# Tile 1's scratch in two w_down blocks, loads in another order, 72 small columns, a last row block in three parts

## What was changed

Tile 1's scratch shrinks to blocks 7 and 8: it shares the buffers `AB` with tile 0, and its two `TT` buffers move to rows 18 to 21 of `actT`. Blocks 9 and 10 (residents 13 and 14) are now issued right after weight pair 11, where they were issued after pairs 14 and 18. The w_out blocks and w_down block 0 (residents 0 to 4) are issued after pair 7, where they were spread behind pairs 4, 5 and 7; pairs 4 and 5 wait for the landing of slots 2 and 3, where pair 4 waited for an input block. In the up projection the small rows start at row 12, so 72 columns are multiplied where 84 were; the first 12 columns of `actTs` are set to zero once. The last row block is multiplied in column parts of 512, 256 and 256, where it was two of 512, and its last scalings and stores are divided between VectorE and ScalarE.

```diff
+C3 = NMETA - 4
+NS3 = NSM - C3
...
-        scr = wd_f32(7, 11)
+        scr = wd_f32(7, 9)
         U2 = [scr[:, 0:527], scr[:, 527:1054]]
-        AB2 = [scr[:, 1054:1581], scr[:, 1581:2108]]
-        GC2 = [scr[:, 2108:2620]]
-        TT2 = [scr[:, 2620:3132], scr[:, 3132:3644]]
-        T1SET = dict(U=U2, AB=AB2, GC=GC2, TT=TT2, tag="2", wd=[("wdown", q) for q in range(7, 11)])
+        GC2 = [scr[:, 1054:1566]]
+        tt2 = actT[:, 18:22, :].rearrange("p a b -> p (a b)").bitcast(F32)
+        TT2 = [tt2[:, 0:512], tt2[:, 512:1024]]
+        T1SET = dict(U=U2, AB=AB, GC=GC2, TT=TT2, tag="2",
+                     wd=[("wdown", 7), ("wdown", 8)] + [("actT", k, 0) for k in range(18, 22)])
...
+            e.memset(actTs[:, :, 0:C3], 0.0)
...
-        RES_AFTER = {4: (0, 1), 5: (2, 3), 7: (4,), 14: (13,), 18: (14,)}
+        RES_AFTER = {7: (0, 1, 2, 3, 4), 11: (13, 14)}
...
-        W_AFTER = {0: [("x1", 0)], 1: [("x1", 2)], 2: [("W", 1)], 3: [("xrot", 1)], 4: [("wdown", 5)]}
+        W_AFTER = {0: [("x1", 0)], 1: [("x1", 2)], 2: [("W", 1)], 3: [("xrot", 1)], 4: [("W", 2)], 5: [("W", 3)]}
...
-                    mm_feat(slot, half, aTs, askeys, NSM, TRF[i][:, half * NSM:(half + 1) * NSM], ("TR", i))
+                    mm_feat(slot, half, aTs, askeys, NS3, TRF[i][:, half * NS3:(half + 1) * NS3], ("TR", i), c0=C3)
...
-            for h in range(2):
-                hs_ = slice(h * 512, (h + 1) * 512)
+            parts = ((0, 512), (512, 768), (768, 1024))
+            for p, (c0, c1) in enumerate(parts):
...
+                if p < 2:
+                    P.op("dve", lambda e, cs_=cs_: e.tensor_tensor(out=x[:, cs_], in0=x[:, cs_], in1=gfin_sb[:, cs_],
+                                                                  op=ALU.mult), reads=[kk, ("ss", n + p), "gfin"], writes=[kk])
...
+            rs = rs_all[:, n:n + 1]
+            P.op("act", lambda e: e.activation(out=x[:, 0:512], in_=x[:, 0:512], func=AF.Copy, scale=rs),
+                 reads=[(xk, 0), ("rs", n)], writes=[(xk, 0)])
+            finals.append(P.op("act", lambda e: e.dma_start(out=yp[r0:r0 + 128, 0:512], in_=x[:, 0:512]),
+                               reads=[(xk, 0)], dsem="D_yl0"))
+            P.op("dve", lambda e: e.scalar_tensor_tensor(out=x[:, 768:1024], in0=x[:, 768:1024], scalar=rs,
+                                                         in1=gfin_sb[:, 768:1024], op0=ALU.mult, op1=ALU.mult),
+                 reads=[(xk, 2), ("rs", n), "gfin"], writes=[(xk, 2)])
+            P.op("dve", lambda e: e.tensor_scalar(out=x[:, 512:768], in0=x[:, 512:768], scalar1=rs, scalar2=None, op0=ALU.mult),
+                 reads=[(xk, 1), ("rs", n)], writes=[(xk, 1)])
+            finals.append(P.op("sp", lambda e: e.dma_start(out=yp[r0:r0 + 128, 512:1024], in_=x[:, 512:1024]),
+                               reads=[(xk, 1), (xk, 2)], dsem="D_yl1"))
```

More of the change, by code:

```diff
@@ L22 @@
 NQ = NSM // 4
+C3 = NMETA - 4
+NS3 = NSM - C3
+NQ3 = NS3 // 4
 DFF = 2816
@@ L259, in build_nc @@
         stf_sb = sm([44, NSEQ, 2], [("stf", c) for c in range(44)])
-        X3p = [sm([2, NQ * 6], [("X3N", i), ("X3H", i), "zeros"]).rearrange("p h (q t) -> p h q t", t=6) for i in range(2)]
-        T3p = [sm([2, NQ * 4], [(("T3", i), h) for h in range(2)]).rearrange("p h (q t) -> p h q t", t=4) for i in range(2)]
+        X3p = [sm([2, NQ3 * 6], [("X3N", i), ("X3H", i), "zeros"]).rearrange("p h (q t) -> p h q t", t=6) for i in range(2)]
+        T3p = [sm([2, NQ3 * 4], [(("T3", i), h) for h in range(2)]).rearrange("p h (q t) -> p h q t", t=4) for i in range(2)]
         hs = sm([D], ["hs"], BF16)
@@ L789, in main_u @@
             b = j % 2
-            u, tag, ab = bs["U"][b], bs["tag"], "AB" + bs["tag"]
+            u, tag, ab = bs["U"][b], bs["tag"], "AB"
             dst_a, dk = aT_of(s)
@@ L1032, in rest @@
                         P.op("act", lambda e: e.activation(
-                            out=tp[:, :, 0:2], in_=tsm[:, :, NMETA // 4, 0:2], func=AF.Copy),
+                            out=tp[:, :, 0:2], in_=tsm[:, :, 1, 0:2], func=AF.Copy),
                             reads=[(ktt, 0), (ktt, 1)] + S1T, writes=kh)
@@ L1105, in small_A @@
             P.op("act", lambda e: e.activation(out=x[:, :, :, 2:6],
-                                               in_=TRF[gsm][:, 0:2 * NSM].rearrange("p (h q t) -> p h q t", h=2, t=4),
+                                               in_=TRF[gsm][:, 0:2 * NS3].rearrange("p (h q t) -> p h q t", h=2, t=4),
                                                func=AF.Copy),
@@ L1110, in hist @@
             def hist(e):
-                e.tensor_copy(out=x[:, :, 1:5, 0:2], in_=x[:, :, 0:4, 4:6])
-                return e.tensor_copy(out=x[:, :, 5:NQ, 0:2], in_=stfV[:, :, j, :, :])
+                e.tensor_copy(out=x[:, :, 1:2, 0:2], in_=x[:, :, 0:1, 4:6])
+                return e.tensor_copy(out=x[:, :, 2:NQ3, 0:2], in_=stfV[:, :, j, :, :])
             P.op("pool", hist, reads=[kx, ("stf", cs[0]), ("stf", cs[1]), "zeros"], writes=[kxh])
-            P.op("pool", lambda e: e.tensor_copy(out=stfV[:, :, j, :, :], in_=x[:, :, 5:NQ, 4:6]),
+            P.op("pool", lambda e: e.tensor_copy(out=stfV[:, :, j, :, :], in_=x[:, :, 2:NQ3, 4:6]),
                  reads=[kx, kxh], writes=[("stf", cs[0]), ("stf", cs[1])])
@@ L1139, in small_C @@
                  reads=[(ktt, 1)], writes=[(ktt, 1)])
-            P.op("pool", lambda e: e.tensor_tensor(out=v3(actTs[:, j, :]), in0=t[:, 1], in1=t[:, 0], op=ALU.mult),
+            P.op("pool", lambda e: e.tensor_tensor(out=v3(actTs[:, j, C3:NSM]), in0=t[:, 1], in1=t[:, 0], op=ALU.mult),
                  reads=[(ktt, 0), (ktt, 1)], writes=[("actTs", j)])
@@ L1177, in s4_last, with f @@
             r0 = (s * 4 + i) * 128
-            g = (galloc(), galloc())
+            parts = ((0, 512), (512, 768), (768, 1024))
             n = nctr[0]
-            nctr[0] += 2
-            for h in range(2):
-                hs_ = slice(h * 512, (h + 1) * 512)
-                kk = (xk, h)
-                def f(e, h=h, hs_=hs_):
+            nctr[0] += 3
+            for p, (c0, c1) in enumerate(parts):
+                cs_ = slice(c0, c1)
+                g = galloc()
+                kk = (xk, p)
+                def f(e, g=g, cs_=cs_, w=c1 - c0):
@@ L1186, in f @@
                     for k in ALLK:
-                        ins = e.matmul(G[g[h]][:, :], lhsT=actT[:, k, i * 128:(i + 1) * 128], rhs=w_down_sb[:, k, hs_],
+                        ins = e.matmul(G[g][:, 0:w], lhsT=actT[:, k, i * 128:(i + 1) * 128], rhs=w_down_sb[:, k, cs_],
                                        start=(k == 0), stop=(k == NFF - 1))
                     return ins
[L1190 to L1198, removed]
+                P.op("pe", f, reads=[("actT", k, i) for k in ALLK] + WDOWN_KEYS, writes=[gk(g), gt(g)])
+                P.op("dve", lambda e, g=g, cs_=cs_, w=c1 - c0: e.tensor_tensor(out=x[:, cs_], in0=G[g][:, 0:w], in1=x[:, cs_],
+                                                                              op=ALU.add),
+                     reads=[gk(g), xk], writes=[kk, gt(g)])
@@ new lines, in s4_last @@
+                gdone(g)
+                P.op("act", lambda e, cs_=cs_, p=p: e.activation(out=hb[:, cs_], in_=x[:, cs_], func=AF.Square,
+                                                                 accum_out=ss_all[:, n + p:n + p + 1]),
+                     reads=[kk], writes=[("ss", n + p), hk])
+                if p < 2:
+                    P.op("dve", lambda e, cs_=cs_: e.tensor_tensor(out=x[:, cs_], in0=x[:, cs_], in1=gfin_sb[:, cs_],
+                                                                  op=ALU.mult), reads=[kk, ("ss", n + p), "gfin"], writes=[kk])
@@ L1199, in s4_last @@
+                if p == 0:
                     P.op("dve", lambda e: e.tensor_scalar(out=ss_all[:, n:n + 1], in0=ss_all[:, n:n + 1], scalar1=1.0 / D,
@@ L1201, in s4_last @@
                          reads=[("ss", n)], writes=[("ss", n)])
-            P.op("act", lambda e: e.activation(out=rs_all[:, n:n + 1], in_=ss_all[:, n + 1:n + 2], func=AF.Sqrt,
+                if p == 1:
+                    P.op("dve", lambda e: e.scalar_tensor_tensor(out=ss_all[:, n:n + 1], in0=ss_all[:, n + 1:n + 2],
+                                                                 scalar=1.0 / D, in1=ss_all[:, n:n + 1], op0=ALU.mult,
+                                                                 op1=ALU.add),
+                         reads=[("ss", n), ("ss", n + 1)], writes=[("ss", n)])
@@ L1203, in s4_last @@
+            P.op("act", lambda e: e.activation(out=rs_all[:, n:n + 1], in_=ss_all[:, n + 2:n + 3], func=AF.Sqrt,
                                                scale=1.0 / D, bias=ss_all[:, n:n + 1]),
-                 reads=[("ss", n), ("ss", n + 1)], writes=[("rs", n)])
+                 reads=[("ss", n), ("ss", n + 2)], writes=[("rs", n)])
             norm_recip(n, 128)
[L1206 to L1213, removed]
+            rs = rs_all[:, n:n + 1]
```

(3 more changed lines are left out.)

## The program it belongs to

```python
def _layer(x, prev_pool, prev_conv, prev_ffn, start_pos, ...):
    proj = _rmsnorm(x, norm_mix) @ w_in                  # -> u | gb | gc | v, 512 channels each
    d, new_pool = _multi_scale_pool(u, prev_pool, start_pos)   # trailing means over 2/4/8/16, minus the token
    a = jnp.einsum('btgc,gcd->btgd', d, w_pool).reshape(Bn, T, POOL_W) * pool_scale
    conv, new_conv = _causal_dwconv(gc * v, prev_conv, conv_w)  # 3 taps
    x = x + jnp.concatenate([a, gb * conv], axis=-1) @ w_out
    up = _rmsnorm(x, norm_ffn) @ w_up                    # 1024 -> 2 x 2816
    upc, new_ffn = _causal_dwconv(up, prev_ffn, ffn_conv_w)     # 3 taps
    upc = upc + ffn_conv_b
    val, gate = upc[..., :D_FF], upc[..., D_FF:]
    x = x + (jax.nn.silu(gate) * val) @ w_down           # 2816 -> 1024
    return x, new_pool, new_conv, new_ffn
# xp = 16 meta tokens + prompt (positions 0..15 dropped from the output); xs = samples with given states
# y = _rmsnorm(x, norm_final) for both; the last rows of u, gc*v and up are returned as new states
```

## Baseline

| what | before |
|---|---|
| median time of 3 runs | 712.57 us |
| profiled execution: its own time | 712.33 us |
| its span, slowest core (core 3) | 710.8 us |
| spans of cores 0 to 7 | 709.1, 705.5, 704.8, 710.8, 709.6, 703.8, 704.2, 709.7 us |
| granted TensorE clock, cores 0 to 7 | 0.992, 0.995, 0.995, 0.989, 0.987, 0.995, 0.996, 0.990 |
| busy share, core 3: TensorE, VectorE, ScalarE, GpSimd | 96%, 69%, 49%, 31% |
| chain that ended last: TensorE, DMA, VectorE, issue | 82%, 8%, 4%, 3% |

### One profiled run, no edit

How to read it: one execution, slowest core, us unless ns; L and a number is a source line. 1 busy time by engine, 2 the same in 40 slices (tenths; PEclk the granted TensorE clock), 3 DMA queues, 4 the chain that set the end, 5 groups by cost and what they waited for, 6 DMA issues and landing times.

```text
span 710.8 us, 12652 instructions; the slowest of 8 cores (703.8 to 710.8 us)
## 1 busy us (share of the span) xinstructions
PE 681.1 (96%) x3726; PEld 328.6 (46%) x3726; DVE 490.1 (69%) x838; ACT 347.9 (49%) x817; POOL 216.9 (31%) x414
## 2 busy tenths in 40 slices
PE   6879999979999999999999999999999999999996
PEld 6534444535554444444444444444444444444442
DVE  4585777778883446788778477777776367888624
ACT  4563433667773223877633334666521135666421
POOL 2172201667772000554520000544420002443300
PEclk9999999989999999999999999999999999999999
DMA  8999963798779758999988563999895334960002
GB/s 202 214 155 174 202 147 69 121 160 133 137 128 146 145 167 164 175 193 198 175 151 142 199 148 51 188 167 164 144 157 96 119 105 85 157 117 0 4 30 89
DMA packets 40469, 98.01 MB, mean 138 GB/s; under 512 B 17086, under 2 KB 17470, under 8 KB 40402
## 3 DMA queue, kind: packets, MB, share of 16 engines
q0 software_dynamic: 18288, 66.59, 58.1%
q1 hardware_dynamic: 21970, 30.35, 14.3%
q10 hardware_dynamic: 144, 0.26, 0.1%
HBM read 150.36 MB, written 10.01 MB: 226 GB/s over the span
## 4 chain that ended last, share of the span: by engine, by line
PE 82%; DMA 8%; DVE 4%; issue 3%; ACT 1%; POOL 0%; DVEq 0%; SPq 0%; ACTq 0%; POOLq 0%
PE G L611 51%; PE G L945 13%; PE G L944 13%; DMA wslot<-w_str 4%; DMA w_down_sb<-w_str 2%; PE TR L611 2%; PE G L1187 1%; DMA x1b<-xp 1%; DVE w_down_sb L806 1%; DMA w_down_sb<-xp 1%; PE TR L567 1%; PE G L899 1%; PE G L898 1%; DVE aT L571 0%; DVE x1b L907 0%
## 5 line engine op out<-in xcount | busy, mean ns | idle before, releaser
L1013 ACT ACTIVATE arena<-G,cst_sb 128x512 f32<-128x512 f32 x176 | 135.4, 776 | 84.9 <-PE G L611 83.6
L611 PE MATMUL G<-aT,wslot 128*128 128x512 bf16 x736 | 165.8, 383 | 1.2 <-DVE arena L1051 0.9
L1042 DVE SCALAR_TENSOR_TENSOR arena<-G,cst_sb,arena 128x512 f32<-128x512 f32 x176 | 124.0, 747 | 44.3 <-ACT Esave L1018 42.8
L611 PE MATMUL G<-aT,sm_arena 128*128 128x512 bf16 x672 | 146.8, 379 | 0.3
L1051 DVE SCALAR_TENSOR_TENSOR arena<-G,cst_sb,arena 128x512 f32<-128x512 f32 x176 | 125.5, 744 | 4.6
L944 PE MATMUL G<-w_down_sb,actT 128*128 128x512 bf16 x330 | 125.1, 379 | 0.0
L945 PE MATMUL G<-w_down_sb,actT 128*128 128x512 bf16 x330 | 125.1, 379 | 0.0
L1022 POOL TENSOR_TENSOR actT<-arena 128x512 bf16<-128x512 f32 x88 | 95.5, 1085 | 74.1 <-ACT arena L1020 56.2
L611 PEld LDWEIGHTS G<-aT,wslot 128*128 128x128 bf16 x736 | 71.1, 99 | 85.2 <-issue 5.3
L611 PEld LDWEIGHTS G<-aT,sm_arena 128*128 128x128 bf16 x672 | 65.5, 98 | 79.3 <-issue 1.2
L496 ACT ACTIVATE hbuf<-x1b 128x1024 bf16<-128x1024 f32 x29 | 30.6, 1057 | 134.8 <-DVE x1b L907 113.2
(11 more groups left out here) (176 smaller groups left out, 763.3 us busy)
## 6 DMA issues: line engine op xcount, KB each, us to landing
wslot<-w_str POOLq DMA_DIRECT2D x58, 512.0 KB, 7.4
sm_arena<-w_str POOLq DMA_DIRECT2D x50, 512.0 KB, 7.4
x1b<-xp SPq DMA_DIRECT2D x13, 512.0 KB, 4.4
yp<-x1b SPq DMA_DIRECT2D x12, 512.0 KB, 2.8
w_down_sb<-w_down POOLq DMA_DIRECT2D x11, 512.0 KB, 10.2
xrot<-xp SPq DMA_DIRECT2D x10, 512.0 KB, 6.2
w_down_sb<-w_str POOLq DMA_DIRECT2D x4, 512.0 KB, 21.1
w_out_sb<-w_out POOLq DMA_DIRECT2D x4, 512.0 KB, 17.6
```

The costliest lines, as they stand in the source:

```text
L611: ins = e.matmul(out_ap, lhsT=wslot[slot][:, k, half * 128:(half + 1) * 128], rhs=rhsT[:, k, c0:c0 + ncols], start=(k == 0), stop=(k == nk ...
L1013: P.op("act", lambda e, tp=tp, g=g, c=c, h=h: e.activation(out=tp[:, h, 2:514], in_=G[g][:, :], func=AF.Identity, scale=cc(C_FW + 3 * c), ...
L1042: P.op("dve", lambda e, g=g, c=c, h=h: e.scalar_tensor_tensor(out=tp[:, h, 1:513], in0=G[g][:, :], scalar=cc(C_FW + 3 * c + 1), in1=tp[:, ...
```

## Measured

The kernel now needs 0.54% less time.

The changed kernel takes 709.41 us (median), the kernel before 712.25 us beside it; the ratio is 0.9946 with a 95% interval of 0.992 to 0.9972. That is 3.9 us of 712.25 (1 less the ratio), a small gain clear of the noise; the ratio, unlike the two medians, leaves out executions in which one die ran at a lower clock. The profiled execution took 708.75 us, with a span of 707.2 us on its slowest core, which is now core 0; core 3, the slowest of the profile before, is now the fastest.

The account below looks back on a forecast made before the run. The prediction took the slowest core to set the time and TensorE to be the engine that must not stop. Savings of about 10 us, less 1.5 us coming back, gave 704 us, 8.5 us under before, range 699 to 709 us.

Parts of the forecast that it names:

- The two blocks leave the busy stretch: Tile 0's up projection: w_down blocks 9 and 10 issued earlier save 3.5 us of TensorE wait and 2.5 us of clock.
- Up-projection weights ahead of w_out: First loads: weights going ahead of w_out shrink the 3.1 us wait for a temporary slot, counted as 1.5 us.
- 72 columns: Small rows of the up projection: 72 columns for 84 cut 352 small matmuls from 38 to perhaps 33 ns, 1.5 us.
- The end: Last row block: add, square and two scalings become narrower and run on two engines, saving 1.2 us.
- 1.5 us to come back as waits of VectorE or of the next weights: Of the about 10 us saved, 1.5 us was expected to return as waits of VectorE or the next weights.
- The way in which it could have ended slower: First 80 us: tile 1's inputs or w_out come late, TensorE idles and its clock falls, giving about 717 us.

## Afterwards

### Why the prediction was wrong

**Main cause of the measured outcome.** The change gains 3.9 us and not the 8.5 us forecast because its largest term, 6.0 us for the early loading of w_down blocks 9 and 10, brought the slowest core nothing that can be told from zero, though it removed the wait it was meant to remove. With this part alone put into the kernel before, the time was 713.15 us beside 713.35 us (ratio 0.9994, 0.9975 to 1.0013, so a gain of 1.8 us at most); with this part alone taken out of the changed kernel the ratio stayed at 0.9947, where the changed kernel has 0.9946. Where it went shows on the mean of the eight cores of the kernel before with this part alone: the stretch of small products in tile 0's up projection fell by 3.8 us (84.3 to 80.5); 1.7 us came back right behind it, where TensorE now waits for VectorE (37.4 us for 35.7), and 1.0 us in the long stretch from the small rows' product with w_down to the last row block (449.7 us for 448.7), which leaves the 0.9 us by which its mean core gained. The 1.0 us lies on single cores. In four of the five profiled kernels that lost the wait and turn tile 1's rows by a transposing transfer, one to three cores get a row block turned late, which costs them 3 to 6 us with the clock behind it, and in each of the four the slowest core is one of these. The metric is the slowest of eight cores, so one such core is enough.

**The step that failed.** The prediction added up the waits of core 3, the slowest in the profile before, and took the sum off the metric: 3.5 us of wait and 2.5 us of clock for the moved loads, about 10 us in all, of which 1.5 us should come back. On core 3 the sum came out, its span fell by 11.6 us, but in part by luck: 8.2 us of it lie in the stretch that the moved loads and the narrower columns were to shorten (7.5 us forecast, before what comes back), and 5.0 us in the first stretch (from the start to the fold of w_pool), where 1.5 us was forecast and the eight cores now lie anywhere from 69.0 to 73.8 us. And core 3 was not the metric. Being the slowest is no property of a core but a draw: over 33 executions of the kernel before each of the eight cores was the slowest at least once. The mean of the cores fell by 4.3 us, and the slowest stayed about as far above the mean as it had been, 4.0 us before and 4.2 us after. Core 5, which had waited only 0.9 us for a weight pair and spanned 703.8 us in the same execution, was on record beside core 3 and showed that most of the 6.0 us was not there to gain on every core.

**Point by point.** *The two blocks leave the busy stretch.* The mechanism was right: TensorE's wait for a weight pair went from 0.9 to 4.0 us to nothing on every core, and came back, 1.0 to 4.0 us, when the two loads were put back alone. The clock behind it is 1.00 again. The stretch of small products is 79.0 to 79.2 us on all cores, where it was 81.7 to 87.3 us. *Up-projection weights ahead of w_out, 1.5 us.* The stretch to the fold of w_pool fell from 73.0 to 71.2 us on the mean, and from 75.0 to 73.8 us on its slowest core; with the old order alone put back it is 73.0 us, and the mean core is 1.7 us slower (704.8 for 703.1). The size was about right on the mean core; in three other profiled kernels with the new order the stretch took 72.4 to 73.2 us, so part of the 1.8 us in this profile is chance. *72 columns, 1.5 us.* Sixteen small matmuls take 0.52 us, as reckoned (38 and 33 ns each over 352 of them make 1.8 us, not 1.5); with 84 columns alone put back the stretch of small products is 1.4 us longer and the mean core 2.4 us slower (705.5 for 703.1). This part is the same on every core: the ratio without it is 0.9978, with it 0.9946, though the intervals overlap. *The end, 1.2 us.* In the profile it gave 0.5 us from the last add to the end of the span, and no run took it out alone: the compute part shrank by 1.1 us, but the last store ends 3.05 us after its issue instead of 2.4 us. *1.5 us to come back as waits of VectorE or of the next weights.* VectorE alone took 1.9 us on every core; the rows turned late were not counted at all, and they add 3.2 us on the slowest core of the profile (451.8 us in its stretch for 448.5).

**The way in which it could have ended slower** was a late input of tile 1 with a fall of the clock. This happened in part: on core 0 the last input block landed 11.8 us after its issue, TensorE waited 4.3 us and the granted clock of those ten microseconds was 0.66. With that input given the transfer engines first the wait fell to 2.2 us on every core, but the time stayed (708.61 us, ratio 0.995): in its profile the three slowest cores are the three whose turned rows came late.

**What shows the late rows to matter.** With three row blocks of tile 1 turned on TensorE instead, the long stretch that held the late cores takes 449.2 to 449.4 us on all eight, the slowest core stands 2.5 us above the mean instead of 4.2 us, and the ratio is 0.9918 (0.9901 to 0.9935; the changed kernel's 0.9946 has an interval that overlaps), although this stretch and the one ahead of it hold about 1.2 us more on an undisturbed core (38.1 for 37.6 us and 449.2 for 448.5 us). The chapter "The three transpose paths" of the Trainium skill's page VectorE: DVE Perf Modes gives the transposing transfer as the slower path of the two for one 128x128 block. Here a whole block of rows, eight of these, took 2.7 us at the median and 9.3 us at worst on core 0 of the changed kernel, and TensorE's eight transposes 0.45 us, which agrees in the order of the two. The rest of the spread of that kernel lies in the first stretch: its five slowest cores wait 4.6 to 5.7 us for tile 1's scaled rows, the other three at most 2.2 us. Giving tile 1's inputs the transfer engines first cut this wait to 2.2 us on every core of the changed kernel; the two edits were not run together.

**What stays open.** In the two profiled kernels that keep the wait for a weight pair (the kernel before, and the changed one with the two loads put back) no core of 16 takes more than 450.1 us from the small rows' product with w_down to the last row block; in the five that lost it and still turn these rows by transfer, 7 cores of 40 take over 451 us. Seven late cores spread at random over the 56 would leave these 16 clear about one time in twelve, so it is not shown that the moved loads make the rows late. What comes late is seen: on five of the seven cores the transposing transfer took its usual time, 6.2 to 6.7 us, but was issued 2.6 to 3.9 us late, because the input block of the row landed 7.1 to 9.8 us after its issue; on core 5 of the changed kernel the issue was 1.3 us late and the transfer took 8.2 us, and on its core 0 the transfer alone was slow, 9.3 us. Why these transfers are slow there, no run tested.

### What to carry to other kernels

When the time is that of the slowest of several cores, read the waits on all of them: a wait that is on every core with the same length can be counted in full, up to what the next engine takes back; a wait that is long on one core is a draw, and taking it away lets the next-worst draw set the time. Size a change by the mean core and by the range of each stretch, and look behind the freed stretch for the engine that had just kept up. Work that costs the same on every core can beat a transfer that costs most cores nothing and is sometimes late: here 1.2 us more of TensorE's time on every core went with a slowest core 1.3 us faster on average (706.1 for 707.4).

### What the runs showed of the hardware

A transposing transfer of one 128-row block landed in 2.7 us at the median and 9.3 us at worst on one core of one execution (core 0 of the changed kernel); the last such transfer of tile 1, issued while weights and inputs are loaded, took 4.2 to 6.5 us on six cores of that execution and 8.2 and 9.3 us on the other two. An input block of 128 rows (512 KB) that lands ahead of it took 3.2 to 6.2 us on these eight cores, and 9.8 us at worst in another kernel (84 columns put back, core 4). A wait of TensorE of about 3 us can cost 3.3 us (core 0 of the changed kernel, 451.8 us for a stretch of 448.5 us, granted clock 1.00 behind it) or 5 to 6 us (core 5 of it, and the slowest core with the blocks alone moved, granted clock 0.50 to 0.71 for some 4 us behind it).
